# Value products of the sparse attention as pairs of 64 stationary columns

**Profiler page.** How to read it: one execution, slowest core, us unless ns; L and a number is a source line. 1 busy time by engine, 2 the same in 40 slices (tenths; PEclk the granted TensorE clock), 3 DMA queues, 4 the chain that set the end, 5 groups by cost and what they waited for, 6 DMA issues and landing times.

```text
span 2058.7 us, 44027 instructions
## 1 busy us (share of the span) xinstructions
PE 1992.0 (97%) x17516; PEld 1881.0 (91%) x17516; DVE 1071.6 (52%) x1648; ACT 922.9 (45%) x1618; POOL 1282.6 (62%) x528
## 2 busy tenths in 40 slices
PE   8999998999999999999998999999999999999998
PEld 8999787888799999999985999999998887899998
DVE  5781677566578725781375677111173245334431
ACT  5433553111243344343456543444446555556553
POOL 6888362000277887888640688877657655677886
PEclk9999999999999999999999999999999999999999
DMA  7445332000145454445420355554354333354552
GB/s 286 163 174 188 129 111 75 3 2 3 49 157 178 169 184 164 166 181 184 144 103 1 144 184 183 198 191 149 140 192 177 134 124 110 126 185 144 183 189 98
DMA packets 40985, 291.46 MB, mean 142 GB/s; under 512 B 4496, under 2 KB 5776, under 8 KB 5904
## 3 DMA queue, kind: packets, MB, share of 16 engines
q1 hardware_dynamic: 40560, 288.26, 39.2%
q10 hardware_dynamic: 288, 1.18, 0.2%
HBM read 288.38 MB, written 1.05 MB: 141 GB/s over the span
## 4 chain that ended last, share of the span: by engine, by line
PE 31%; issue 27%; POOLq 20%; POOL 19%; ACT 1%; DVE 1%; DMA 0%; DVEq 0%; SPq 0%; ACTq 0%
POOLq L2095 19%; POOL w_low L2091 19%; PE ps L635 9%; PE ps L643 9%; PE ps L639 9%; PE ps L1458 2%; PE ps L1446 1%; PE ps L1436 1%; POOLq L2090 0%; DMA X<-x_in 0%; ACT units L1997 0%; POOLq L2107 0%; ACT units L1528 0%; DVE units L2117 0%; ACT w_high L1528 0%
## 5 line engine op out<-in xcount | busy, mean ns | idle before, releaser
L2091 POOL TENSOR_TENSOR w_low<-wring,w_high 128x1024 fp32r<-128x1024 f32 x524 | 1282.3, 2462 | 759.6 <-ACT w_high L1528 729.7
L635 PE MATMUL ps<-in_high,w_high 128*128 128x256 f32 (+1 forms) x2808 | 810.0, 288 | 12.7 <-POOL w_low L2091 4.3
L643 PE MATMUL ps<-in_high,w_low 128*128 128x256 f32 (+1 forms) x2808 | 801.4, 285 | 0.0
L639 PE MATMUL ps<-in_low,w_high 128*128 128x256 f32 (+1 forms) x2808 | 799.6, 285 | 0.0
L1528 ACT ACTIVATE w_high<-wring 128x1024 fp32r<-128x1024 f32 x524 | 542.6, 1055 | 258.7 <-PE ps L635 253.3
L635 PEld LDWEIGHTS ps<-in_high,w_high 128*128 128x128 f32 x2808 | 530.9, 189 | 25.8 <-issue 15.9
L643 PEld LDWEIGHTS ps<-in_high,w_low 128*128 128x128 f32 x2808 | 531.2, 189 | 0.0
L639 PEld LDWEIGHTS ps<-in_low,w_high 128*128 128x128 f32 x2808 | 530.1, 189 | 0.4
L635 PE MATMUL ps<-hid_high,w_high 128*128 128x272 f32 (+1 forms) x880 | 250.6, 285 | 0.0
L643 PE MATMUL ps<-hid_high,w_low 128*128 128x272 f32 (+1 forms) x880 | 250.5, 285 | 0.0
L639 PE MATMUL ps<-hid_low,w_high 128*128 128x272 f32 (+1 forms) x880 | 250.0, 284 | 0.0
(11 more groups left out here) (353 smaller groups left out, 2625.6 us busy)
## 6 DMA issues: line engine op xcount, KB each, us to landing
wring<-stream SPq DMA_DIRECT2D x270, 1024.0 KB, 4.8
con<-consts SPq DMA_DIRECT2D x1, 2199.0 KB, 16.6
X<-x_in SPq DMA_DIRECT2D x1, 1088.0 KB, 8.1
units<-decay ACTq DMA_DIRECT2D x1, 1024.0 KB, 4.9
out<-AL SPq DMA_DIRECT2D x4, 256.0 KB, 2.2
AL<-stream SPq DMA_DIRECT2D x2, 256.0 KB, 19.9
par<-params SPq DMA_DIRECT2D x1, 187.0 KB, 6.0
con<-consts ACTq DMA_DIRECT2D x1, 130.0 KB, 5.3
```

The costliest lines, as they stand in the source:

```text
L635: mm = pe.matmul(o, wh, high(k), start=(k == 0), stop=False)
L639: mm = pe.matmul(o, wh, low(k), start=False, stop=False)
L643: mm = pe.matmul(o, wl, high(k), start=False, stop=(k == kt - 1))
L2091: pool.tensor_tensor(w_low[:, (half + h) % SPLIT_RING, :], wring[:, slot, h * HALF * P:(h + 1) * HALF * P], w_high[:, (half + h) % SPLIT_R ...
```

**Old kernel.**

| | before |
|---|---|
| measured time, median of 3 | 2061.96 us (2059.77 to 2067.17) |
| profiled execution, span | 2058.7 us |
| TensorE busy, weight loads | 1992.0 us (97%), 1881.0 us (91%) |
| VectorE, ScalarE, GpSimd busy | 1071.6, 922.9, 1282.6 us |
| value products (L1336) | 40 instructions, 1086.6 to 1133.6 us |

**Computes.**

```
logits[h]  = q[h] @ k.T * scale            # per group g, 128 queries at a time
probs[h]   = softmax(where(selected, logits[h], NEG))
o[h]       = probs[h] @ v                  # 64 values for each query
out        = concat(o) @ w_o
```

**Change tried.** Each value product of 128 stationary columns and 512 moving ones becomes two: the first has 64 stationary columns, writes partitions 0 to 63 and streams heads 0 and 2, the second has the same 64 stationary columns, writes partitions 64 to 127 and streams heads 1 and 3. The output halves that nobody read are no longer written. The same parts are accumulated in the same order, and the semaphore follows the last product as before.

```diff
+            def heads_apart(v, par):
+                return v.rearrange("p (u r t) -> p r u t", u=2, r=2)[:, par, :, :]
+
             def ds_values(n, g, c, t0, keys, parts):
...
                 pe.wait_ge(S["ds_probs_copied"], n + 1)
                 for kc, (k0, KC, v) in enumerate(parts):
-                    mm = pe.matmul(ps[:, 7, :], v, at_pt[0:KC, kc, :, :].rearrange("p h t -> p (h t)"),
-                                   start=(kc == 0), stop=(kc == len(parts) - 1))
+                    for par in range(2):
+                        mm = pe.matmul(heads_apart(ps[HD * par:HD * par + HD, 7, :], par), v[:, 0:HD],
+                                       at_pt[0:KC, kc, par:4:2, :], start=(kc == 0), stop=(kc == len(parts) - 1))
                 mm.then_inc(S["ds_o_ready"], 1)
```

**After the run.** The kernel needs nearly the same time, 0.28% less.

| | before | after |
|---|---|---|
| median of 22 runs each | 2060.82 us (2056.97 to 2068.83) | 2058.54 us (2050.46 to 2062.07) |
| ratio to before, estimated over the runs | | 0.9972, 95% interval 0.9961 to 0.9984 |
| profiled execution, span | 2058.7 us | 2055.0 us |
| value products | 40 instructions of 512 columns | 80 instructions of 256 columns |
| stage: first value product to first product of the output projection | 1086.63 to 1133.68 = 47.05 us | 1080.86 to 1122.03 = 41.17 us |

What follows compares the result with a forecast made beforehand. With TensorE and ScalarE taking turns and value products on the path, 6.4 us from parts plus 1 from the last step make 7.4; losses of 1 at the start and 1 by clock leave 5.5: 2056.5 us, 8 in 10 within 2050 to 2062.

Steps and rivals of the forecast that it cites:

- TensorE's value products are on the path: Sparse attention: TensorE and ScalarE take turns, last steps' loop turns in 6.06 us, TensorE waiting 1.74, so value-product length counts.
- What one part gains: Value products: overlapping pairs take 0.54 us a part instead of 0.86, 0.32 less.
- Sum before losses: Eight steps of value products: 20 parts give 6.4 us, the last step about 1 us more, 7.4 in all.
- the last step's low clock: Last step ran at about half the rate (4.66 us for 3.01), so its three parts give about 1 us more.
- VectorE and the selection take 1 us back at the start: First three steps of the sparse attention: VectorE and the selection may take back 1 us of the gain.
- The clock falls a step earlier and takes about 1 us: Last stretch: a TensorE that idles more may lose the granted clock a step earlier, about 1 us on average.
- The other side: Value products: pairs don't overlap, 40 extra instructions each show a 0.14 us load, 5.5 us added, 2067 us; slower given 0.03.

**Why the prediction was right, and where its steps were off.**

The prediction was 2056.5 us (2050 to 2062), 5.5 us faster than the 2061.96 then known; measured were 2058.54 us against 2060.82: 2.3 us between the medians, 5.8 us by the ratio over all runs (0.9972, interval 0.9961 to 0.9984). The stage that was changed, from the first value product to the output projection (its eight steps are counted 0 to 7), became 5.9 us shorter (47.05 to 41.17 us) in the profiled executions. The main cause of the gain: the two products of a pair run at the same time in the two halves of TensorE's columns. Four instructions of 256 moving columns went through in 0.58 us, where the two of 512 columns that they replace took 1.0 us (2.01 us for four). With the very same 80 instructions, but all of one half issued before the other, two took 0.57 us, eight took 2.30 us instead of 1.16, and the kernel became slower than before by 0.66% (0.46 to 0.86%). With products of half the stationary columns and nothing beside them, four took 2.00 us, so narrowness by itself saves nothing.

- **TensorE's value products are on the path.** Right. In the first four steps TensorE is always busy, in the last it takes turns with ScalarE, and either way most of the cut came through: 0.75 us of 0.85 in each of the four steps with two parts of keys, 1.14 us of 1.28 in the first of the steps with three.
- **What one part gains.** Forecast 0.32 us a part, from 0.43 us for a wide instruction and 0.135 us for one of a pair. Right mechanism, size off: 0.75 / 2 = 0.375 and 1.14 / 3 = 0.38 us. The pair's figure, taken from paired products elsewhere in the kernel, held (1.16 / 8 = 0.145 with two parts, 1.59 / 12 = 0.133 with three). The wide one's 0.43 us is what two neighbours of 128 rows are apart, but the step's four wide ones take 2.01 us and not 1.72: each run of equal rows costs some 0.15 us more, and the forecast left that out. So a part costs 1.01 us before and 0.58 after, a difference of 0.43. Of this 0.05 us a part is lost again behind the products: the first filler after narrow products takes 0.21 us to the next, after wide ones 0.11.
- **Sum before losses.** Forecast 7.4 us, of which 1 us was to come from the last step's low clock and 6.4 us from the parts. (7.4 less two losses of 1 us is 5.4, written as 5.5.) With the clock held at full rate by fillers, with and without the change, the stage differs by 7.14 us, all of it from the parts: 0.7 us more than they were given.
- **VectorE and the selection take 1 us back at the start.** Wrong: steps 0 to 2 gained 0.75, 0.76 and 0.74 us, as much as step 3.
- **The clock falls a step earlier and takes about 1 us.** Right in kind. It fell two steps earlier, at the value products of step 5 instead of step 7 (granted clock 0.73, 0.73 and 0.95 in steps 5 to 7, before 1.00, 1.00 and 0.58), and once more for the first 4 us of the output projection (0.59, before 1.00). With ten more filler instructions in the waits of steps 5 to 7 nothing of this happened, and the stage was 3.1 us shorter; the same fillers made the kernel before 1.9 us shorter there. So in the stage the clock cost the changed kernel 1.2 us more than the kernel before, and by estimate about 1.5 us behind it, which the forecast had not. In the forecast the clock gave 1 us in the last step and took 1. That the errors nearly cancel is luck, and part of why the total fits: 5.4, and 0.7 for the parts, and 1 for the start, less 1.2 for the clock, is the stage's 5.9 us.
- **The other side: no overlap, 40 exposed loads of 0.14 us, 2067 us.** It didn't happen, and where the overlap was taken away by issuing one half after the other, it wasn't exposed loads that cost: lone narrow instructions of equal rows were 0.215 us apart, half of the wide one's 0.43. A step's value products took 0.29 us more than the wide ones, with two parts and with three alike, which goes with the rows changing twice as often and not with the number of loads; in eight steps that is 2.3 us. The stage became 8.8 us longer, the rest of it mostly by a clock that fell deeper (0.57 and 0.55 in steps 5 and 6); the kernel took 2074.74 us, against 2061.09, and the part outside the stage isn't explained.

The Trainium skill, "TensorE: Matmul & The Clock Gate", Part 3 ("Packing small matmuls — row/col tiling"), says that small products placed in different column tiles run concurrently in the array, and gives 2.38 times for three of 32 columns. The trace agrees in kind for two of 64 columns: 2.30 us against 1.16 us for the same eight instructions, 1.98 times.

What stays open: why a single border between the halves showed no overlap (0.31 us from the last instruction of one half to the first of the other). It lay between a product of 128 rows and one of 16, where the pairs of the change have equal rows. A change of rows inside one half took as long (0.30 us), which speaks for the rows as the reason, but no run has a border between equal rows. Nor do the runs part the halves of the array's columns from the halves of the output partitions, which always go together. That both products of a pair have the same stationary values isn't what lets them overlap: the paired products of the time mixing have different ones, and four of them, of 128 moving columns, start two at a time and go in 0.27 us, where fillers of 128 columns are 0.11 us apart each. The time of the whole kernel can't be split further either: its runs spread by 12 us, about twice the effect, and executions differ by some 6 us before the stage even begins.

**What to carry to other kernels.**

Where half of a product's output is thrown away, issue the halves that are needed as two products on different halves of the columns, one right behind the other, part by part; here the same products with all parts of one half first cost more than the wide ones. Take the cost of a short group of products from the start of its first to the start of the next work on the engine: the distance of two like neighbours leaves out what the changes of rows cost, here 0.29 us of 2.01. And when TensorE gets faster in a loop in which it waits for another engine, look at the granted clock of each step: here 3.1 us in the stage were lost to it, and fillers in the waits brought them back. What fillers are worth in the whole kernel has to be timed on each kernel: the one before had no measurable gain (ratio 0.9999, 0.9978 to 1.0021).

**What the runs showed of the hardware.**

- Half as many stationary columns make a float32 product no cheaper: four instructions of 512 moving columns take 2.00 us with 64 columns and 2.01 us with 128.
- Between float32 products of 128 rows the time goes with the moving columns, with no fixed share to be seen: 0.215 us for 256 and 0.43 us for 512.
- Each run of products of equal rows costs some 0.15 us on top (an estimate: 0.29 us left over for two runs, 0.58 us for four), whether it holds two instructions or four.
- Two products of 64 stationary columns in different halves start within 0.01 us of each other and take the time of one: four instructions in 0.58 us, against two in 0.57 us where neighbours share a half.
- With waits of 1.7 to 1.9 us left open the granted clock of the changed kernel fell to 0.73 in steps of 6.42 us; with 10 short instructions in them it stayed at 1.00 and the steps took 5.14 and 4.70 us. The kernel before had waits of 1.74 us too and kept 1.00 in its steps of 6.07 and 6.06 us.
